# Waiting for both weight slabs before the first tile pair of a stage

### What is the reference?

```python
# first block, T = 528, two layers
h = h + hybrid_mixer(rmsnorm(h, norm_mix_g[l]), w_in[l], ..., w_out[l], cos, sin)
h = h + conv_glu_ffn(rmsnorm(h, norm_ffn_g[l]), ffn_w_up[l], ffn_conv_w[l], ffn_conv_b[l], ffn_w_down[l])
# then rmsnorm(h, final_norm_g)[:, N_META:]; second block, T = 512, two layers
x = x + 0.5 * _swiglu_ffn(_rmsnorm(x, ffn1_norm[i]), ffn1_w_gate_up[i], ffn1_w_down[i])
x = x + (_diff_attention(...) if i % 2 == 0 else _chunked_sgu(...))   # each with an in- and an out-projection
x = x + 0.5 * _swiglu_ffn(_rmsnorm(x, ffn2_norm[i]), ffn2_w_gate_up[i], ffn2_w_down[i])
```

### What does the change do?

In `first_pair` the waits for the second slab and for the second PSUM slot stand ahead of the first step, beside those for the first slab and slot; before, they stood at step 4 (`LAG`), where the second tile begins. The order of the matmuls is the same.

```diff
-                for step in range(KD + LAG):
-                    if step in (0, LAG):
-                        slab_ready(st.base + step // LAG)
-                        slot_free(step // LAG, tile0 // 2)
+                for s in range(2):
+                    slab_ready(st.base + s)
+                    slot_free(s, tile0 // 2)
+                for step in range(KD + LAG):
                     if n is not None and step == MEANS_AT:
                         norm_means(n)
```

### Where does the old version spend its time?

The page is one execution under the profiler, slowest core; times in us unless marked ns, Lnnn a source line. Parts: engine busy times, 40 slices in busy tenths (PEclk is TensorE's granted clock), DMA queues, the critical chain, the costliest instruction groups (busy, mean ns, idle before and its releaser), DMA issues.

```text
span 3846.0 us, 55900 instructions
## 1 busy us (share of the span) xinstructions
PE 3673.6 (96%) x20870; PEld 3137.8 (82%) x20870; DVE 1766.1 (46%) x2440; ACT 1150.7 (30%) x1622; POOL 1342.8 (35%) x530
## 2 busy tenths in 40 slices
PE   7999999999999999999988878999999989899999
PEld 7994999989958999988876656888888868778887
DVE  4343552542434525552458765424542453634242
ACT  4333332324333323322222243212222223532221
POOL 3210344433102344344433302444444434334443
PEclk9996999999978999999999878999999999999999
DMA  3210232322101333333322201333333323223333
GB/s 110 61 45 0 76 96 83 97 69 77 37 16 51 90 90 88 87 88 97 93 82 66 66 1 44 93 93 93 93 95 93 99 84 88 76 76 89 98 93 93
DMA packets 570031, 294.79 MB, mean 77 GB/s; under 512 B 10663, under 2 KB 568230, under 8 KB 569782
## 3 DMA queue, kind: packets, MB, share of 16 engines
q1 hardware_dynamic: 568724, 291.39, 26.1%
q0 software_dynamic: 768, 1.11, 0.1%
q10 hardware_dynamic: 418, 0.62, 0.0%
HBM read 291.00 MB, written 2.10 MB: 76 GB/s over the span
## 4 chain that ended last, share of the span: by engine, by line
issue 49%; PE 39%; POOL 10%; DVE 1%; ACT 0%; POOLq 0%; DMA 0%; SPq 0%; ACTq 0%; DVEq 0%
PE big L1717 34%; POOL wlow L634 10%; PE big L1758 1%; PE misc L1906 1%; PE misc L1889 1%; POOLq L176 0%; DMA load_xin<-in_x 0%; PE misc L1822 0%; PE misc L1899 0%; DVE acc L1152 0%; PE misc L1782 0%; DVE mix_lev L1401 0%; PE misc L1936 0%; PE misc L1771 0%; PE misc L1903 0%
## 5 line engine op out<-in xcount | busy, mean ns | idle before, releaser
L634 POOL TENSOR_TENSOR wlow<-raw,whigh 128x1024 fp32r<-128x1024 f32 (+1 forms) x508 | 1332.5, 2624 | 2471.5 <-ACT whigh L648 2471.4
L648 ACT CAST whigh<-raw 128x1024 fp32r<-128x1024 f32 (+1 forms) x508 | 563.9, 1110 | 2126.8 <-PE big L1717 2042.8
L1717 PE MATMUL big<-xhigh,whigh 128*128 128x512 f32 (+1 forms) x2160 | 680.7, 351 | 0.6 <-POOL wlow L634 0.3
L1717 PE MATMUL big<-xlow,whigh 128*128 128x512 f32 (+1 forms) x2160 | 673.9, 348 | 0.0
L1717 PE MATMUL big<-xhigh,wlow 128*128 128x512 f32 (+1 forms) x2160 | 671.1, 347 | 0.0
L1717 PE MATMUL big<-ffn_x2l,whigh 128*128 128x264 f32 (+1 forms) x2016 | 539.7, 322 | 0.0
L1717 PE MATMUL big<-ffn_x2h,whigh 128*128 128x264 f32 (+1 forms) x2016 | 537.0, 320 | 2.1 <-DVE ffn_zg L1309 2.1
L1717 PE MATMUL big<-ffn_x2h,wlow 128*128 128x264 f32 (+1 forms) x2016 | 538.3, 321 | 0.0
L1717 PEld LDWEIGHTS big<-xhigh,whigh 128*128 128x128 f32 x2160 | 377.8, 190 | 61.2 <-issue 6.2
L1717 PEld LDWEIGHTS big<-xlow,whigh 128*128 128x128 f32 x2160 | 377.2, 190 | 57.3 <-issue 5.3
L1717 PE MATMUL big<-ffn_hidl,whigh 128*128 128x264 f32 (+1 forms) x1408 | 421.4, 340 | 0.0
(11 more groups left out here) (335 smaller groups left out, 3736.8 us busy)
## 6 DMA issues: line engine op xcount, KB each, us to landing
raw<-in_ffn_w_gate_up SPq DMA_DIRECT2D x176, 512.0 KB, 3.7
raw<-in_ffn_w_down SPq DMA_DIRECT2D x96, 704.0 KB, 4.5
raw<-in_ffn_w_up SPq DMA_DIRECT2D x88, 512.0 KB, 3.7
raw<-in_w_in SPq DMA_DIRECT2D x52, 512.0 KB, 3.8
raw<-in_gmlp_w_in SPq DMA_DIRECT2D x32, 512.0 KB, 4.1
raw<-in_attn_w_in SPq DMA_DIRECT2D x24, 512.0 KB, 3.7
raw<-in_w_out SPq DMA_DIRECT2D x16, 512.0 KB, 3.8
raw<-in_gmlp_w_out SPq DMA_DIRECT2D x16, 512.0 KB, 3.8
```

Of the source, the lines that this page charges most:

```text
L634: eng.tensor_tensor(wlow[:, at0:at0 + n], raw[:, at0:at0 + n], whigh[:, at0:at0 + n].bitcast(F32), ALU.subtract).then_inc(slab_split, 1)
L648: eng.copy(whigh[:, at0:at0 + w], raw[:, at0:at0 + w]).then_inc(high_rounded, 1)
L1717: mm = eng.matmul(wide(big, slot, T)[:, c:c + n], w[:, (s * KC + k) * P:(s * KC + k + 1) * P], x[:, (x0 + k) * width + c:(x0 + k) * width ...
```

### How fast was the old version?

| | |
|---|---|
| median of 3 runs | 3841.26 us (3839.54 to 3847.85) |
| profiled execution: own time, span | 3847.85 us, 3846.0 us |
| PE busy | 3673.6 us (96%) |
| POOL / ACT / DVE busy | 1342.8 us (35%) / 1150.7 us (30%) / 1766.1 us (46%) |
| mean granted TensorE clock | 0.956 of full |
| L634 GpSimd low part of a slab | 508 times, mean 2624 ns |
| L648 ScalarE high part of a slab | 508 times, mean 1110 ns |

### What happened to the run time?

New time over old: 1.0075, so slower.

The changed kernel takes 3872.52 us (median of 4 runs, 3868.40 to 3875.88) against 3842.66 us of the kernel before on the same chip (3839.54 to 3847.85): a ratio of 1.0075, 95% interval 1.0063 to 1.0087. Of 3842.66 us that is a loss of 29 us, 24 to 33.

A forecast was written before the change was run, and what follows sets the result against it. TensorE was taken to set the pace, held by the second slab's split. Moved steps (6 x 2.8 = 17 us) plus 8 us of fallen clock made 25 us, so 3866 us, 8 times in 10 between 3856 and 3873.

The forecast's parts named there:

- Only the six feed-forward entries lose; the seven other stages have both slabs split long before.: At stage entries: the other seven stages begin after a norm or mixer with both slabs split, and cost nothing.
- The slab's low part from GpSimd ends the wait.: At feed-forward entries: after the previous stage's last matmul ScalarE rounds, GpSimd subtracts; six waits, 5.0 us before the change.
- Four steps of 2.8 us move behind the wait, six times, 17 us.: At the six feed-forward entries: four TensorE steps, 2.8 us together, move behind the second slab's wait, 17 us in all.
- Nothing later takes the shift back.: After the feed-forward entries: the wait for the sum of squares occurs three times, put at entries that are not feed-forward.
- The way to no loss that the prediction named: Norm's chain on VectorE sets when the second pair may begin; moved steps fill an existing wait; 3841 us, same 0.03.
- The idle stretch grows to 3.7 us and the clock falls.: At feed-forward entries: TensorE's idle stretch grows from 0.9 to 3.7 us, and the granted clock may fall after it.
- The fall costs 1.7 us each, at most entries but not all, 8 us.: Behind feed-forward waits: each clock fall loses 1.7 us; at all but one or two entries, 7 to 10 us, forecast 8.
- the case that the prediction named for the upper end: Clock falls behind the feed-forward waits last longer than the one seen, giving 3873 us.

### Why was the prediction right, and the one term that was too small?

The main cause of the loss: at the entries of the six feed-forward parts the second weight slab cannot be split before the previous stage's last matmul is done, and the change puts TensorE's first four steps (each three matmuls on one weight block of the first tile) behind that split instead of beside it. This costs 17.0 us, and another 11.9 us because TensorE then idles for 3.76 us in one piece and comes back at half clock. Together these are 28.9 us. They are read in the traces at each entry as the stretch from the end of the wait to the norm's first small product, which follows six steps in both kernels. The measured ratio of 1.0075 (1.0063 to 1.0087) is 28.8 us, 24 to 33. That the two meet so closely is in part chance, as the spans of the two profiled executions differ by 24.9 us.

- *Only the six feed-forward entries lose; the seven other stages have both slabs split long before.* Right. With the early wait in those seven alone the kernel took 0.9992 (0.9983 to 1.0001) of the time before.
- *The slab's low part from GpSimd ends the wait.* Right. With the PSUM slot's wait alone up front the ratio was 1.0010 (1.0000 to 1.0019): VectorE frees the slot after 1.1 to 1.4 us of idling, and then the steps cover what is left of the split. With the change the wait ends on GpSimd at all six entries.
- *Four steps of 2.8 us move behind the wait, six times, 17 us.* Right: with TensorE kept busy through the wait, so that the clock held, the stretches behind it grew by 17.0 us over the six entries, and the time by a ratio of 1.0036 (1.0022 to 1.0050), which is 14 us, 8 to 19.
- *Nothing later takes the shift back.* Right. TensorE's wait for the sum of squares stayed at 15.4 us and three times, and at the first matmul behind the interleaved pair the six entries together were still 29.4 us later. The way to no loss that the prediction named, a VectorE chain that ends later than TensorE anyway, was not there: at the last entry the last sum is done at 3489.90 (an addition of 0.68 us from 3489.22), and TensorE comes to it at 3497.35. In the kernel before it was done at 3470.73, and TensorE came at 3472.52.
- *The idle stretch grows to 3.7 us and the clock falls.* Right in kind: 3.76 or 3.77 us at all six, and a granted clock of 0.50 to 0.72 over the next 6 us, where it was 1.00 in the kernel before. Of its two levels, 1.2 and 2.4 GHz, the lower held for the whole 6 us at the last entry.
- *The fall costs 1.7 us each, at most entries but not all, 8 us.* This term was too small: it was 11.9 us. It was sized by one fall, a mean clock of 0.63 over 4.6 us (and four or five such falls are 7 to 8.5 us; the 10 at the end of its 7 to 10 takes all six). The clock fell at all six entries. The stretch to the norm's product tells the cost, with the change against the run in which TensorE was kept busy: the first three falls cost 1.5 us each (7.44 against 5.98 us, and alike), the last three 2.3 to 2.7 us each (8.40 against 5.68 us at the last). So the forecast of 3866 us came out 6.5 us under the 3872.52 measured, which lies only 0.5 us inside its range of 3856 to 3873. What came is the case that the prediction named for the upper end, falls that last longer than the one seen; 1.4 of the 6.5 us are the time before, 3842.66 and not 3841.26 us.

The Trainium skill, page "TensorE: Matmul & The Clock Gate", section "What's actually happening" in Part 1, describes a gate with two states: half rate by default and after idling, full rate after activity. The trace agrees: stretches that lie wholly in one state read 0.50 or 1.00, and the values between, 0.72 or 0.56, are means over a window that holds both. Behind the first entry's wait, windows of 1 us read 0.50, 0.50, 0.50, 0.81, 1.00 and 1.00.

### What carries over to other kernels?

When a program interleaves two tiles so that the first covers the preparation of the second, the steps that stand ahead of the second's wait hide that preparation, and moving the wait forward takes as many of them out of hiding as it passes; look in the timeline for what those steps run beside before moving a wait. A wait of TensorE costs more than its length if the clock falls behind it: measure the stretch from the wait's end to a fixed later instruction in both kernels, and read the granted clock in it, rather than adding up waits (the waits here grew by 17.6 us, the time by 29). Where such a wait cannot be avoided, products whose result is thrown away held the clock here (a ratio of 1.0036 and not 1.0075). To size a clock term, take several falls of the trace, not one.

### What did the runs show of the hardware?

The length of the idle stretch alone did not decide whether the clock fell. With 2.15 to 2.24 us of idling at the wait it fell at three feed-forward entries of six, and of two entries with the same 2.15 us it fell at one; with 0.7 to 1.4 us it did not fall at any of these entries, and with 3.76 us it fell at all six. After the same wait of 3.33 us in the norm of the first T=512 feed-forward part, the kernel before came back slowly, its 16 products taking 3.44 us (a mean clock of 0.63 over 4.6 us), and the one in which TensorE was kept busy in the early wait at full clock, 2.05 us (1.00 over 4.6 us); PE's timeline of the two:

```profile
1635.42 3.44 PE L1782 MATMUL misc<-squares_sb,rcol 128*128 128x128 f32 x16 [3.33 <-DVE rcol L1221]
```

```profile
1645.85 2.05 PE L1788 MATMUL misc<-squares_sb,rcol 128*128 128x128 f32 x16 [3.33 <-DVE rcol L1221]
```

What else decides it these runs do not tell.
